# Swapping two weight panels at the start of the second layer, and a narrower list of steps that deferred work may pass

## The edit

The memory values' panel (`copy`) now comes first and the memory keys' panel (`norm`) after the transposes; the step `forget_sum` is planned after the second instead of the third part of the queries' panel; and `rows_T` (the transposes of rows) is taken off the list of steps that a deferred late half may pass, in the whole program. The amount of work is unchanged.

```diff
     st = pl.norm_rows("h", "gates", both=True, summed=outs)
-    evs = [pl.panel("o_w_mem_kv", 0, CW, "side", "norm", gs=128, dst=("g1", 1))]
+    evs = [pl.panel("o_w_mem_kv", CW, CW, "side", "copy", dst=("g1", 2))]
     pl.transposed(st, "x", ROW["o_norm"])
-    evs.append(pl.panel("o_w_mem_kv", CW, CW, "side", "copy", dst=("g1", 2)))
+    evs.append(pl.panel("o_w_mem_kv", 0, CW, "side", "norm", gs=128, dst=("g1", 1)))
     pl.tile_ready = {}
     W = "o_w_in"
     pl.panel(W, 6144, 12, "x", "forget", "row")
...
-    pl.at(pl.pos + 2, forget_sum)
+    pl.at(pl.pos + 1, forget_sum)
     evs.append(pl.panel(W, 6156, CW, "x", "norm", gs=128, dst=("g1", 0)))
...
-PASSABLE = ("sub", "split", "rows_T", "evac_norm", "evac_copy", ...
+PASSABLE = ("sub", "split", "evac_norm", "evac_copy", ...
```

More of the change, by code:

```diff
@@ L761, in retention @@
     return lambda: ret_out(1)
-PASSABLE = ("sub", "split", "rows_T", "evac_norm", "evac_copy", "evac_gate", "evac_conv_h", "evac_conv_c", "evac_conv_b",
+PASSABLE = ("sub", "split", "evac_norm", "evac_copy", "evac_gate", "evac_conv_h", "evac_conv_c", "evac_conv_b",
             "evac_conv_z", "qkT", "scores", "PT", "pv", "oT", "forget_rows", "mod", "mod_out", "mod_take", "gate_diag", "gate_rows", "load", "g_q", "gqa_kT", "g_scores", "g_exps", "g_norm", "g_PT", "g_pv", "ret_arg", "ret_exp", "ret_two", "kfb", "forget_turn")
```

## What the kernel has to compute

```python
def odd_layer(h, mem, norm_g, w_in, w_out, c_qn, c_kn, c_fb, x_qn, x_kn, mem_g, w_mem_kv):
    u = rms_norm(h, norm_g)
    proj = u @ w_in
    cuts = np.cumsum([C_WIDTH] * 4 + [C_HEADS] + [X_WIDTH] * 2)[:-1].tolist()
    cq, ck, cv, cz, cf, xq, xz = jnp.split(proj, cuts, axis=-1)
    yc = forgetting_attention(cq, ck, cv, cf, c_fb, c_qn, c_kn)
    yx = memory_cross_attention(xq, mem, mem_g, w_mem_kv, x_qn, x_kn)
    y = jnp.concatenate([yc * jax.nn.silu(cz), yx * jax.nn.silu(xz)], axis=-1)
    return h + y @ w_out

def memory_cross_attention(q, mem, mem_g, w_mem_kv, q_g, k_g):
    mk, mv = jnp.split(rms_norm(mem, mem_g) @ w_mem_kv, 2, axis=-1)
    ...   # q and mk are RMS-normed by head (128 wide), mv is used as it is; softmax attention

def forgetting_attention(q, k, v, f_logit, f_bias, q_g, k_g):
    log_f = jax.nn.log_sigmoid(f_logit.astype(jnp.float32) + f_bias.astype(jnp.float32))
    cum = jnp.cumsum(log_f, axis=1).transpose(0, 2, 1)
    ...   # causal softmax attention on normed q and k with cum[t] - cum[s] added to the scores
```

## Where the time went without the edit

| | |
|---|---|
| median of 3 runs | 994.82 us (994.48 to 999.13) |
| the profiled execution | 994.82 us, its span 993.0 us |
| PE (TensorE matmul) busy | 925.3 us, 93% |
| DVE (VectorE) busy | 680.8 us, 69% |
| ACT (ScalarE) busy | 498.6 us, 50% |
| POOL (GpSimd) busy | 64.6 us, 7% |
| chain that ended last | PE 50%, issue 24%, DVE 16%, ACT 5% |

### Profiler output for the unedited kernel

How to read it: one execution, slowest core, us unless ns; L and a number is a source line. 1 busy time by engine, 2 the same in 40 slices (tenths; PEclk the granted TensorE clock), 3 DMA queues, 4 the chain that set the end, 5 groups by cost and what they waited for, 6 DMA issues and landing times.

```text
span 993.0 us, 14688 instructions
## 1 busy us (share of the span) xinstructions
PE 925.3 (93%) x5582; PEld 805.2 (81%) x5582; DVE 680.8 (69%) x1041; ACT 498.6 (50%) x870; POOL 64.6 (7%) x59
## 2 busy tenths in 40 slices
PE   5999898898999999999989898999899599999996
PEld 4788786898987788989869787786688499989885
DVE  5578888768776658788877765758746557764653
ACT  5564555454444555555557545546634554433441
POOL 0201101000000011001101000100001000000000
PEclk9999899899999999999989999999999799999999
DMA  8544543634565555857575655262222356763841
GB/s 317 177 155 139 196 160 112 233 128 152 209 226 179 192 168 191 276 198 274 192 237 185 213 161 181 75 212 86 87 84 86 127 170 212 259 197 97 286 159 43
DMA packets 91815, 174.59 MB, mean 176 GB/s; under 512 B 6733, under 2 KB 11234, under 8 KB 91746
## 3 DMA queue, kind: packets, MB, share of 16 engines
q1 hardware_dynamic: 89248, 166.79, 50.2%
q0 software_dynamic: 1760, 6.24, 1.9%
q10 hardware_dynamic: 738, 0.61, 0.3%
HBM read 172.56 MB, written 1.06 MB: 175 GB/s over the span
## 4 chain that ended last, share of the span: by engine, by line
PE 50%; issue 24%; DVE 16%; ACT 5%; POOL 2%; DMA 2%; DVEq 0%; SPq 0%; POOLq 0%; ACTq 0%
PE acc L1044 9%; PE acc L1046 9%; PE acc L1045 9%; DVE wlo L1679 4%; PE acc L1063 4%; PE acc L1065 4%; PE acc L1064 4%; POOL small L2164 2%; DVE macc L1917 2%; ACT whi L1365 2%; PE tp L1159 1%; DMA raw<-in_o_w_in 1%; DMA raw<-in_e_w_in 1%; DVE nmx L1872 1%; DVE small L1724 1%
## 5 line engine op out<-in xcount | busy, mean ns | idle before, releaser
L1679 DVE TENSOR_TENSOR wlo<-raw,whi 128x1024 fp32r<-128x1024 f32 (+2 forms) x278 | 323.8, 1175 | 129.2 <-ACT whi L1365 128.6
L1365 ACT CAST whi<-raw 128x1024 fp32r<-128x1024 f32 (+2 forms) x278 | 277.5, 1012 | 145.4 <-PE acc L1046 78.6
L1063 PE MATMUL acc<-xhi,whi 128*128 128x256 f32 x736 | 215.9, 293 | 0.7 <-issue 0.7
L1065 PE MATMUL acc<-xlo,whi 128*128 128x256 f32 x736 | 210.3, 286 | 0.0
L1064 PE MATMUL acc<-xhi,wlo 128*128 128x256 f32 x736 | 210.2, 286 | 0.0
L1044 PE MATMUL acc<-whi,xhi 128*128 128x512 f32 (+1 forms) x352 | 146.0, 415 | 7.6 <-DVE wlo L1679 4.3
L1063 PEld LDWEIGHTS acc<-xhi,whi 128*128 128x128 f32 x736 | 143.2, 195 | 3.5 <-issue 3.2
L1064 PEld LDWEIGHTS acc<-xhi,wlo 128*128 128x128 f32 x736 | 143.3, 195 | 0.8 <-issue 0.5
L1065 PEld LDWEIGHTS acc<-xlo,whi 128*128 128x128 f32 x736 | 143.1, 194 | 0.0
L1046 PE MATMUL acc<-whi,xlo 128*128 128x512 f32 (+1 forms) x352 | 139.2, 395 | 0.0
L1045 PE MATMUL acc<-wlo,xhi 128*128 128x512 f32 (+1 forms) x352 | 138.4, 393 | 0.0
(11 more groups left out here) (332 smaller groups left out, 1203.9 us busy)
## 6 DMA issues: line engine op xcount, KB each, us to landing
raw<-in_e_w_in SPq DMA_DIRECT2D x56, 512.0 KB, 5.6
raw<-in_o_w_in SPq DMA_DIRECT2D x56, 512.0 KB, 5.5
raw<-in_w_mod SPq DMA_DIRECT2D x48, 512.0 KB, 4.4
raw<-in_w_ffn_in SPq DMA_DIRECT2D x40, 512.0 KB, 5.0
raw<-in_w_in SPq DMA_DIRECT2D x28, 512.0 KB, 3.8
raw<-in_w_ffn_out SPq DMA_DIRECT2D x22, 512.0 KB, 4.4
raw<-in_e_w_out SPq DMA_DIRECT2D x16, 512.0 KB, 4.7
raw<-in_o_w_out SPq DMA_DIRECT2D x16, 512.0 KB, 5.0
```

The lines of the kernel that those rows point to most:

```text
L1063: mm(o, wh, hi, start=a, stop=False, skip_group_check=True)
L1065: last = mm(o, wh, lo, start=False, stop=z, skip_group_check=True)
L1365: nc.scalar.copy(whi[:, s.i % SPLIT_SLOTS, 0:s.nk, 0:n], raw[:, s.raw.i % RAW_SLOTS, s.koff:s.koff + s.nk, 0:n]).then_inc(S["hi_ready"], 1)
L1679: tt(wlo[:, slot, 0:s.nk, 0:n], raw[:, s.raw.i % RAW_SLOTS, s.koff:s.koff + s.nk, 0:n], whi[:, slot, 0:s.nk, 0:n].bitcast(F32), ALU.subtra ...
```

## On the chip

Change in run time: +0.93%.

The kernel became slower: 1003.25 us in the median of 12 runs (999.69 to 1007.13), against 994.32 us before (12 runs, 990.79 to 999.13). The ratio is 1.0093, with a 95% interval of 1.0075 to 1.0111, so some 7.5 to 11 us. The profiled execution of after took 1000.91 us, its span 999.1 us; PE is busy for 927.2 us (93%), DVE for 681.2 us (68%), ACT for 498.6 us (50%) and POOL for 66.8 us (7%). The shares of busy time hardly tell the two kernels apart; the stretch does.

The account below looks back on a forecast made before the run. TensorE was taken to bound the stretch; the queries' panel 2.1 us late and a 2.6 us wait at the cumulative sum put the third part's end 3.9 us later. 994.8 + 3.9 gave 998.7 us, range 995.2 to 1002.0.

Parts of the forecast that it names:

- The direction: Whole kernel: slower, 998.7 us from 994.8 us; slower by over 0.5% was given 0.38, within 0.5% 0.57.
- the two places: TensorE's losses at the queries' panel, 2.1 us, and ahead of the cumulative sum, a wait of some 2.6 us.
- the sum: The forecast's addition for the stretch: third part ends near 352.9 us against 349.06 before, 3.9 us later.
- The queries' panel waits for the accumulator of the keys' norm: Ahead of the queries' panel: accumulator released at about 340.3 us, where the panel began at 338.16 before; 2.1 us lost.
- The cumulative sum one part earlier makes TensorE wait for the logarithm: At the cumulative sum: TensorE there at about 346 us, sum possible at about 348.6 us, a wait of some 2.6 us.
- a microsecond or two: Remark that pauses of TensorE could lower its granted clock and add this much; not included in the 3.9 us.
- The narrower list costs under a microsecond: Next stage, once, where transposes meet a pending half: the narrower list bears only there, under a microsecond.
- Nothing behind takes it back: Behind the stretch: little can take back the 3.9 us, as TensorE stays busy.
- The way to the other side: Later heads, with slack in waits on VectorE and ScalarE, give all back; earlier masks and values help: 994.0 us.

## Afterwards

### Why the prediction was wrong

The prediction was 998.7 us with a range of 995.2 to 1002.0 us, and within 0.5% as the likeliest outcome. Measured were 1003.25 us against 994.32 us before, a ratio of 1.0093 (1.0075 to 1.0111). The direction and the two places were right. The size was not: in the stretch the sum had 3.9 us, and 7.46 us came.

**The main cause of the outcome.** TensorE, which bounds this stretch, was made to wait twice, and each wait was followed by a part at half clock (1.2 and not 2.4 GHz). The first wait, 2.95 us, is for the accumulator that the late norm of the memory keys still holds; the second, 1.85 us where before waits 0.48 us, is for the logarithm ahead of the cumulative sum. In the traces the stretch from the rows' norm to the first head grew from 50.77 to 58.23 us, by 7.46 us, and the next stage by 0.81 us, together 8.3 us. Each part of the change put in alone gave its share of the stretch: the two panels swapped 4.37 us, the cumulative sum one part earlier 3.11 us, the narrower list 0.01 us (and 1.53 us in the next stage). The shares add up to 7.49 us. (The ratios of the whole kernels, 1.0064, 1.0045 and 1.0024, add up to more than 1.0093, but each is uncertain by 0.2 to 0.3%; the split rests on the traces, one execution of each kernel.) Filling the two pauses with products that nobody reads, with the change otherwise whole, kept the clock full and brought the stretch from 7.46 down to 4.66 us over before, and the kernel to 999.25 us, 1.0056 of before (1.0036 to 1.0077).

**The queries' panel waits for the accumulator of the keys' norm: right, and undersized.** The prediction had that panel 2.1 us later. It came 3.0 us later (337.26 + 3.93 = 341.19 us, before 338.16 us; the profiled execution of after was 3.93 us ahead of that of before when the stretch began, so that much is added), after a wait of 2.95 us that the keys' late multiplication released. The term that was off is GpSimd's power, taken as 1.64 us from the row of before, and 2.63 us in its new place. In the row of before it ran beside operations of VectorE that read one operand from PSUM (L1713); in its new place it started while VectorE subtracted the halves of weights (L1679), which reads two SBUF tiles. The Trainium skill (SBUF — State Buffer, "SBUF: two separate sides") says that GpSimd and VectorE share a pair of SBUF ports, and that an operation of VectorE with two SBUF inputs holds it for its whole length against a GpSimd operation that reads SBUF. The rows agree: the keys' power took 2.54 to 2.64 us in the five kernels where it started within such a subtraction of 1024 columns, 1.64 us where it did not. The kernel before shows the same at the queries' norm, 30 us later, so its trace already held the larger figure:

```profile
323.89 1.65 DVE L1713 SCALAR_TENSOR_TENSOR xlo<-spsum,cols,xhi 128x256 fp32r<-128x256 f32 x4
...
354.55 1.22 DVE L1679 TENSOR_TENSOR wlo<-raw,whi 128x1024 fp32r<-128x1024 f32 x1
354.73 2.56 POOL L2164 TENSOR_TENSOR small<-small,half_neg 128x8 f32<-128x8 f32 x1 [4.11 <-DVE small L1640]
356.16 1.23 DVE L1679 TENSOR_TENSOR wlo<-raw,whi 128x1024 fp32r<-128x1024 f32 x1 [0.39 <-ACT whi L1365]
```

That page has the pair held by whichever of the two starts first. The other way round the rows do not bear it out, and they decide: the subtraction at 356.16 us began within the power's 2.56 us and took 1.23 us all the same. No run took the subtraction away, so the cause of the longer power is read from the traces and not shown by an experiment.

**That wait is the accumulator's: right.** With the forget gate's panel put ahead of the keys', so that the queries take the other accumulator, the wait of 2.9 us ahead of the queries' panel was gone: it began at once behind the panel ahead of it, though the last step of the keys' norm was 4.3 us later than with the swap alone. The kernel still took 1001.99 us, 1.0080 of before, because the late multiplication, now waiting for GpSimd ahead of the logarithm, held up VectorE and the wait moved on to the sum, 3.3 us. With the gate's panel and both its steps ahead of the keys' panel no wait of TensorE in the stretch was over 0.8 us, and the kernel took 996.39 us, 1.0018 of before (0.9996 to 1.0041).

**The cumulative sum one part earlier makes TensorE wait for the logarithm: right.** The prediction said 2.6 us; the wait was 1.85 us in the changed kernel and 2.0 us with this part alone, against 0.48 us before. TensorE came to it later than foreseen, which made the wait shorter and the outcome no better. The forget gate's transposes, foreseen at 343.1 us behind VectorE's queue, ran at 341.75 + 3.93 = 345.68 us, behind the late and slow first part of the queries' panel, without a wait of their own, and the sum began at 346.82 + 3.93 = 350.75 us, where the prediction had 348.6 us.

**The clock was left out of the sum: this is the step that failed.** The prediction said that pauses could lower the granted clock and add "a microsecond or two", and then summed 3.9 us without it. In the traces a part at half clock (1.2 GHz of 2.4 GHz) followed each of the five pauses of 1.85 to 3.35 us in this stretch: two in the changed kernel, one with the swap alone, one with the sum alone, one with the gate's panel ahead. The kernels whose waits stayed at 0.8 us or less had none behind 325 us. (One such part around 318 us is there in every kernel, before included, and no long wait stands ahead of it, but sixteen products of 128x1 that take 1.95 us; whether they bring it was not tested.) The first part of the queries' panel took 4.49 us (337.26 to 341.75) where it had taken 2.94 us. With filled pauses 2.80 us of the stretch came back. So of the 7.46 us the pauses are 4.66 us, where the sum had 3.9 us, and the clock is 2.80 us, where it had nothing. With the two microseconds of its remark added, the sum would still have been short, at 5.9 us. The Trainium skill (TensorE: Matmul & The Clock Gate, "HAM oscillation — how this bites in real kernels") describes this: waits between bursts of products bring the clock down, and the next burst starts at half rate. The traces of this stretch agree, with waits of 1.85 to 3.35 us, as the filled pauses show.

It is not certain in each execution, though. Further on, where the two kernels do the same work, the same pause of TensorE stands in both traces. Before first, then after: the product behind the pause, and 10 us of each engine's busy time with the granted clock third from the end.

```profile
620.35 0.47 PE L1044 MATMUL acc<-whi,xhi 128*128 128x512 f32 x1 [1.96 <-issue]
620.00:630.00 10.00, 9.65 (x35) 7.85 (x36) 6.36 (x9) 7.93 (x14) 0.00 (x0) 0.83 0.12 37
...
624.64 0.47 PE L1044 MATMUL acc<-whi,xhi 128*128 128x512 f32 x1 [1.96 <-issue]
624.00:634.00 10.00, 9.36 (x41) 7.81 (x42) 6.36 (x9) 8.97 (x16) 0.00 (x0) 1.00 0.15 45
```

The granted clock is 0.83 in the one and stays full in the other. So a pause of some 2 us can bring half clock and need not, and how often it does so in the executions that have no trace is open.

**The narrower list costs under a microsecond: undersized.** Alone it cost 1.53 us in the next stage, where the context's transposes wait 1.2 us because a late half of the scores is done ahead of their subtraction; in the changed kernel that wait is 1.16 us. There the stage is only 0.81 us longer than before, but it also had some 3 us less at half clock (a granted clock of 0.86 against 0.80 from 505 to 530 us); against the kernel with the swap alone, whose clock there is the same, it is 1.57 us longer.

**Nothing behind takes it back: right.** The lag held through the stages that follow: the profiled execution of after, 3.93 us ahead of that of before when the stretch began, was 3.53 us behind it at the first head, 4.34 us at the end of the next stage and 6.1 us at the end. The way to the other side, that later heads give the time back, did not come about.

The medians differ by 8.9 us and the two places by 8.3 us, which lies inside the interval. The 3.93 us by which the profiled executions differ ahead of the change can't come from it; single pairs of executions are no measure of such a change, and the stretch's own length is.

### What to carry to other kernels

On an engine that is busy all the time, price a new wait as its length plus the slow products that may follow it; here 4.66 us of pauses became 7.46 us. Take the time of a step from a row that has the same neighbours on the other engines: GpSimd's power had rows of 1.64 and of 2.56 us in the trace of before. Before moving a panel whose result comes out of PSUM in several steps, look two panels on for who takes the same accumulator, and look for what stands behind its last step in VectorE's queue: moving only the first conflict away moved the wait and did not remove it. A step that fetches a result from a chain over three engines should stand as late as its reader allows; one part of a panel earlier cost 3.1 us.

### What the runs showed of the hardware

Products added in a pause made a kernel faster: 33 products of 128x256 that nobody reads (2.55 and 1.71 us) turned a ratio of 1.0093 into 1.0056, as the clock stayed at full speed. A wait of 2.0 us was enough to be followed by half clock, with TensorE otherwise busy before and behind it; a pause of 1.96 us further on was followed by it in one trace and not in another. GpSimd's power on 128x8 took 1.64 us in one place and 2.63 us in another, where it had started within a subtraction of two SBUF tiles by VectorE. A subtraction of that kind that started within the power's own time was not slowed: 1.23 us at 356.16 us in the kernel before, as elsewhere.
